# Folding the shared products earlier and reordering copies and adds in two seven-product MLPs

## The edit

It does five things. The shared products of chunks 0 to 2 are added to the quarters by a new `fold`, one quad after each of up tiles 1 to 4 of the last chunk; the last chunk's own shared bank is read straight into the quarters by two operations; `restore` is then one operation instead of four. `shared` loses its rotated index. ScalarE's `quad_high` copies of the first quad are all issued ahead of the hidden copies of the same up tile (before, some came behind them). `low_taps(0)` moves ahead of two squares and now waits for `folded`, and `low_taps(1)` moves from the convolution phase into the MLP's end. GpSimd's adds of squares 1 and 2 come ahead of all low parts of quad 2.

```diff
@@ -267,7 +267,7 @@
         TL = at("TL", A, 40 * KB, [P, H_RING, 8, HALF_S], F32R)
         H11, H12, H21, H22, H_T1, H_T3, H_T4, H_T2 = range(8)
         even_kept = tmp[:, 1]
-        shared_at = at("shared", A, 80 * KB, [P, QUADS, 2, HALF_S])
+        shared = at("shared", A, 80 * KB, [P, QUADS, 2, HALF_S])
         t_sums = sqb[:].rearrange("p c n -> p (c n)")
 
         Q2H = at("Q2H", A, 0, [P, HEADS, S], F32R)
@@ -374,7 +374,7 @@
         sums_hi, sums_lo = sem("sums_hi"), sem("sums_lo")
         quad_sums, quad_hi, quad_lo, side_lo = sem("quad_sums"), sem("quad_hi"), sem("quad_lo"), sem("side_lo")
         products_made, products_read = sem("products_made"), sem("products_read")
-        restored = sem("restored")
+        restored, folded = sem("restored"), sem("folded")
         last_m_hi, last_m_lo = sem("last_m_hi"), sem("last_m_lo")
         gate_z, gate_s = sem("gate_z"), sem("gate_s")
         u_done, uh_done, ul_done = sem("u_done"), sem("uh_done"), sem("ul_done")
@@ -502,10 +502,6 @@
             return raw[:, n % RING, 4 * half:4 * half + 4].rearrange("p s m -> p (s m)")
 
         SUM_A, SUM_B = PS[:, STAT], PS[:, RB]
-
-        def shared(u):
-
-            return shared_at[:, (u + 1) % QUADS]
 
         def read_bank(T0, j):
 
@@ -736,14 +732,12 @@
                             quad_lows(n0, u)
                         lo_range(n0 + 2 * quads, n0 + 2 * quads + RING)
                 add_output(job, 0)
-                quad_lows(n0, 1)
-                quad_lows(n0, 2, (A11, A12))
-                add_output(job, 1)
-                quad_lows(n0, 2, (A22,))
-                add_output(job, 2)
-                lo_range(n0 + 2 * quads, n0 + 2 * quads + 1)
-                add_output(job, 3)
-                add_output(job, 4)
+                for u in range(1, quads):
+                    quad_lows(n0, u)
+                    if u == quads - 1:
+                        lo_range(n0 + 2 * quads, n0 + 2 * quads + 1)
+                    add_output(job, 2 * u - 1)
+                    add_output(job, 2 * u)
                 lo_range(n0 + 2 * quads + 1, after + 1)
                 add_output(job, KT - 3)
                 add_output(job, KT - 2)
@@ -1197,20 +1191,15 @@
                     n0, _, quads = down_block(layer, c)
                     for t in range(1 if c else 0, CHUNK):
                         n = up_block(layer, c, t)[0]
-                        h = 2 * (n - n0 + RING)
-                        if h == 0 or h == 2:
-                            quad_high(n0, h)
-                        elif h < 0 and (c or t >= 4):
+                        if n >= n0 - RING:
+                            quad_high(n0, 2 * (n - n0 + RING))
+                            quad_high(n0, 2 * (n - n0 + RING) + 1)
+                        elif c or t >= 4:
                             hi(n + RING)
                         if t % 2:
                             hidden_odd(c, t)
                         else:
                             hidden_even(c, t)
-                        if h == 0 or h == 2:
-                            quad_high(n0, h + 1)
-                        elif h == 4:
-                            quad_high(n0, 4)
-                            quad_high(n0, 5)
                         if c == NCHUNK - 1 and t == 1:
                             sc.wait_ge(restored, KT // 2 * layer + 1)
                             sc.activation(parts(TH, LAST_M, H11, 2), M[:, KT - 1], ACT.Copy).then_inc(last_m_hi, 1)
@@ -1225,14 +1214,16 @@
                 square_m(0)
                 for h in range(8, 2 * PRODUCTS + 1):
                     quad_high(n0, h)
+                if layer == 0:
+                    sc.wait_ge(dw_low_done, 1)
+                    sc.wait_ge(folded, 1)
+                    low_taps(0)
                 square_m(1)
                 square_m(2)
                 for h in range(2 * PRODUCTS + 1, 3 * PRODUCTS):
                     quad_high(n0, h)
                 if layer == 0:
-                    sc.wait_ge(dw_low_done, 1)
-                    sc.wait_ge(restored, 2)
-                    low_taps(0)
+                    low_taps(1)
                 n = n0 + 2 * quads
                 hi(n)
                 square_m(3)
@@ -1283,7 +1274,7 @@
                         first = TAPS - POOL_TAPS + t
                         sc.activation(dst, U[:, j % 2, first:first + S], ACT.Copy,
                                       scale=col("w_dw", j * TAPS + first)).then_inc(products_done, 1)
-                    if j < KT - 1:
+                    if 1 <= j < KT - 1:
                         low_taps(j + 1)
             hi_range(done, BLOCK0["pw2"] + 4)
 
@@ -1820,23 +1811,36 @@
                     v.wait_ge(products_read, r)
                     d, bank = quarters(u), PS[:, read_bank(T0, j)]
                     whole = in_halves(bank)
+                    first, second = [whole[:, i:i + 1].broadcast_to((P, 2, HALF_S)) for i in range(2)]
                     if layer == c == u == j == 0:
                         v.wait_ge(dw_low_done, 1)
-                    out = (shared(u), d[:, 0:2], d[:, 2:4], d[:, 1:4:2])[j]
-                    x = whole[:, 0:1].broadcast_to((P, 2, HALF_S)) if j == 3 else whole
+                    if j == 0 and c == NCHUNK - 1:
+                        step(tt(d[:, 0:4:3], d[:, 0:4:3], first, ALU.add))
+                        out, x = d[:, 2:4], second
+                    else:
+                        out = (shared[:, u], d[:, 0:2], d[:, 2:4], d[:, 1:4:2])[j]
+                        x = first if j == 3 else whole
                     if c == 0 and j < 3:
                         v.tensor_copy(out, x).then_inc(products_read, 1)
                     else:
                         tt(out, out, x, ALU.add).then_inc(products_read, 1)
 
+                def fold(u, done):
+
+                    v.wait_ge(products_read, done)
+                    d = quarters(u)
+                    for i, out in enumerate((d[:, 0:4:3], d[:, 2:4])):
+                        ins = tt(out, out, shared[:, u, i:i + 1].broadcast_to((P, 2, HALF_S)), ALU.add)
+                        if u == 2 and i == 1:
+                            sig(ins, folded, layer + 1)
+                        else:
+                            step(ins)
+
                 def restore(u, done):
 
                     v.wait_ge(products_read, done)
-                    d, e = quarters(u), shared(u)
-                    step(tt(d[:, 0:4:3], d[:, 0:4:3], e[:, 0:1].broadcast_to((P, 2, HALF_S)), ALU.add))
-                    tt(d[:, 2], d[:, 3], d[:, 2], ALU.subtract)
-                    step(tt(d[:, 3], d[:, 3], e[:, 1], ALU.add))
-                    tt(d[:, 1], d[:, 3], d[:, 1], ALU.subtract).then_inc(restored, 1)
+                    d = quarters(u)
+                    tt(d[:, 1:3], d[:, 3:4].broadcast_to((P, 2, HALF_S)), d[:, 1:3], ALU.subtract).then_inc(restored, 1)
 
                 for c in range(NCHUNK):
                     last = c == NCHUNK - 1
@@ -1862,6 +1866,8 @@
                         if t == 4:
                             quad_sum(n0, 0, S1)
                             quad_sum(n0, 0, S2)
+                        if last and t <= 4:
+                            fold((t + 2) % 4, READS * QUAD0[n0])
                         if last and t == 1:
                             restore(KT // 2 - 1, READS * QUAD0[n0])
                     if last:
```

## The computation

```python
def squared_relu_mlp(h, w1, w2):
    return jnp.square(jax.nn.relu(h @ w1)) @ w2

def first_block(x, ...):
    for i in range(DEPTH):                      # DEPTH = 2
        ...                                     # i = 0: attention and short convolution; i = 1: conformer_conv
        x = x + rms_norm(m, g[1])
        h = rms_norm(x, g[2])
        x = x + rms_norm(squared_relu_mlp(h, mlp_w1[i], mlp_w2[i]), g[3])
    return x                                    # x: 512 x 1024, d_ff = 4096
```

## Baseline

| | before |
|---|---|
| time, median of 3 runs | 1758.58 us (1756.3 to 1763.45) |
| profiled execution: its own time, its span | 1756.3 us, 1754.5 us |
| PE busy | 1720.8 us (98%) |
| VectorE, ScalarE, GpSimd busy | 62%, 44%, 54% |
| granted TensorE clock, mean | 0.993 |
| chain that ended last | PE 85%, DVE 7%, ACT 3%, POOL 2% |

### One profiled run, no edit

How to read it: one execution, slowest core, us unless ns; L and a number is a source line. 1 busy time by engine, 2 the same in 40 slices (tenths; PEclk the granted TensorE clock), 3 DMA queues, 4 the chain that set the end, 5 groups by cost and what they waited for, 6 DMA issues and landing times.

```text
span 1754.5 us, 25884 instructions
## 1 busy us (share of the span) xinstructions
PE 1720.8 (98%) x9327; PEld 1483.3 (85%) x9327; DVE 1091.6 (62%) x1693; ACT 774.9 (44%) x1301; POOL 952.4 (54%) x583
## 2 busy tenths in 40 slices
PE   8999999999999998999999999999999999999999
PEld 6887888989898877878898989889888888888887
DVE  6458657776768779856776676877766244444200
ACT  6338545344434556554534343455367332222221
POOL 3457546555555668755655555666445544444442
PEclk9999999999999899999999999999999999999999
DMA  5532121423132213122142313222210232222232
GB/s 185 138 99 61 37 73 61 145 73 133 61 132 85 85 48 109 60 85 96 61 145 72 127 66 133 85 84 73 98 39 25 84 107 97 96 96 96 99 105 72
DMA packets 46103, 158.84 MB, mean 91 GB/s; under 512 B 5744, under 2 KB 6000, under 8 KB 46000
## 3 DMA queue, kind: packets, MB, share of 16 engines
q1 hardware_dynamic: 46000, 157.45, 26.8%
HBM read 153.10 MB, written 2.10 MB: 88 GB/s over the span
## 4 chain that ended last, share of the span: by engine, by line
PE 85%; DVE 7%; ACT 3%; POOL 2%; issue 2%; DMA 1%; SPq 0%; DVEq 0%; ACTq 0%; POOLq 0%
PE PS L2197 24%; PE PS L2199 24%; PE PS L2198 24%; PE PS L2266 2%; DVE PS L1459 1%; PE PS L2302 1%; PE PS L2297 1%; PE PS L2298 1%; DVE PS L1451 1%; PE PS L2207 1%; PE PS L2459 1%; DMA raw<-weights 1%; DVE sqb L1451 1%; POOL TL L713 1%; POOL wl L628 1%
## 5 line engine op out<-in xcount | busy, mean ns | idle before, releaser
L2198 PE MATMUL PS<-XLR,wh 128*128 128x512 f32 x1216 | 474.2, 390 | 0.0
L638 POOL TENSOR_TENSOR wl<-raw,wh 128x1024 fp32r<-128x1024 f32 x92 | 223.4, 2430 | 260.0 <-ACT wh L1430 120.8
L628 POOL TENSOR_TENSOR wl<-raw,wh 128x1024 fp32r<-128x1024 f32 x109 | 262.8, 2417 | 179.7 <-ACT wh L891 179.7
L2197 PE MATMUL PS<-XHR,wh 128*128 128x512 f32 x888 | 348.7, 393 | 6.5 <-POOL wl L779 6.1
L2199 PE MATMUL PS<-XHR,wl 128*128 128x512 f32 x888 | 346.7, 390 | 0.0
L891 ACT ACTIVATE wh<-raw 128x1024 fp32r<-128x1024 f32 x171 | 179.4, 1056 | 284.8 <-PE PS L2199 238.5
L2198 PEld LDWEIGHTS PS<-XLR,wh 128*128 128x128 f32 x1216 | 229.0, 188 | 46.9
L2197 PE MATMUL PS<-TH,wh 128*128 128x256 f32 (+1 forms) x872 | 250.5, 287 | 1.1 <-DVE M L1828 1.0
L2198 PE MATMUL PS<-TL,wh 128*128 128x256 f32 (+1 forms) x872 | 250.2, 287 | 0.0
L2199 PE MATMUL PS<-TH,wl 128*128 128x256 f32 (+1 forms) x872 | 250.1, 287 | 0.0
L2197 PEld LDWEIGHTS PS<-XHR,wh 128*128 128x128 f32 x888 | 167.4, 189 | 41.9 <-POOL wl L779 6.6
(11 more groups left out here) (372 smaller groups left out, 3418.5 us busy)
## 6 DMA issues: line engine op xcount, KB each, us to landing
raw<-weights SPq DMA_DIRECT2D x287, 512.0 KB, 3.3
X<-x_t SPq DMA_DIRECT2D x8, 256.0 KB, 7.4
out_t<-X SPq DMA_DIRECT2D x8, 256.0 KB, 4.3
KH<-rope_h SPq DMA_DIRECT2D x4, 128.0 KB, 5.2
KL<-rope_l SPq DMA_DIRECT2D x4, 128.0 KB, 5.4
QH<-XHR SPq DMA_DIRECT2D x16, 32.0 KB, 2.0
QL<-XLR SPq DMA_DIRECT2D x16, 32.0 KB, 2.0
pos_i<-positions SPq DMA_DIRECT2D x1, 256.0 KB, 9.2
```

The costliest lines, as they stand in the source:

```text
L628: pool.tensor_tensor(wl[:, WPOS[n]], raw[:, n % RING], wh[:, WPOS[n]].bitcast(F32), ALU.subtract).then_inc(w_lo, 1)
L638: pool.tensor_tensor(wl[:, s], raw[:, j], wh[:, s].bitcast(F32), ALU.subtract).then_inc(w_lo, 1)
L2197: pe.matmul(out, wa, xa, start=start, stop=False)
L2198: pe.matmul(out, wa, xb, start=False, stop=False)
```

## A guess before measuring

TensorE, busy 98% of the span, was taken to bound the kernel. A gain of 7.3 + 4.1 = 11.4 us at the MLP ends, less 2 us for new waits, gave about 9.5 us net: 1749 us, range 1744 to 1757 us.

## Measured

The edit cost 0.79% of the run time.

| | before | after |
|---|---|---|
| time, median | 1760.64 us (4 runs) | 1773.62 us (4 runs, 1771.93 to 1777.75) |
| ratio, 95% interval | | 1.0079 [1.0059, 1.0097] |
| span of the profiled execution | 1754.5 us | 1769.8 us |
| TensorE busy, mean granted clock | 1720.8 us, 0.993 | 1724.3 us, 0.988 |

What follows compares the result with a forecast made beforehand.

Steps and rivals of the forecast that it cites:

- Step 1: Ends of both MLPs: gap before the first sum of squares shrinks to 0 to 1 us, 6.2 us per boundary, gain 11.4 us.
- Step 2: Last chunk's up tiles: VectorE has room for the operations moved out of the MLP's end; squares 2 to 4 us earlier.
- Step 3: S2's copy ahead of tile 6's hidden copies: pair 2.1 us later, 17 us if reaching TensorE in eight chunks, about 1764 us.
- Step 4: Small new waits, such as those from the reordered GpSimd adds and the folds: 2 us taken off the gain.
- The fear of the reordered GpSimd adds: GpSimd's reordered adds might cause small new waits, part of the 2 us taken off the gain.

## Review

### Why the prediction was wrong

The change made the kernel slower by 0.8% (1.0079 [1.0059, 1.0097], median 1773.62 us beside 1760.64 us), where 1749 us, about 10 us less, was forecast.

**The main cause.** The operands of the down products came late. VectorE stood waiting for ScalarE's hidden copies, and in the last chunk it had the folds to do as well. So TensorE, which waits almost nowhere in the MLPs before, got 17.2 us of new waits and a lower clock behind some. Two parts of the change did it, about equally. The first is the new order of ScalarE's copies: with it undone the changed kernel took 1.0004 of the time before, 0.75% less than with it. The second is the folds: with seven of eight operations in each MLP left out, which gives incomplete outputs, it took 0.9992. With both out it took 0.9932 [0.9915, 0.9949], about the gain that was forecast.

**Step 1, the ends of the two MLPs: the right mechanism, a size that came out with some luck.** The prediction had the gaps at the ends of the MLPs shrink to 0 to 1 us and each end take 6.2 us, 11.4 us less in all. They took 5.5 us each instead of 13.5 and 10.3 us, about 12.9 us less. VectorE's timeline shows the shortened restoring. Before the change this was the last of its four operations:

```profile
589.66 0.43 DVE L1451 TENSOR_TENSOR M<-M 128x256 f32<-128x256 f32 x1
```

After it, these are the last read and the one operation that is left:

```profile
598.05 0.69 DVE L1442 TENSOR_TENSOR M<-M,PS 128x512 f32<-128x512 f32 x1 [0.75 <-PE PS L2205]
598.78 1.31 DVE L1442 TENSOR_TENSOR M<-M 128x512 f32<-128x512 f32 x1
```

It ends at 600.09, 3.9 us before TensorE is through with its products; before the change the last of the four ended at 590.09 and the products at 590.11. From there to the end of GpSimd's last add it is 3.5 us in both kernels (to 593.55 and 603.59), so the shorter restoring, and not the new order of GpSimd's adds, closed the gap. The lower clock that had followed the gap went with it: the granted clock in this end was 0.62 before (590.1 to 603.6) and is 1.00 after (603.9 to 609.4).

The luck is in the last operation. It took 1.31 us in both MLPs of the changed kernel, where GpSimd's weight subtraction began 0.9 us before the last read. In the kernel without the folds and with the old order of copies, which has no new waits, that subtraction began together with the read in the first MLP, and the same operation took 2.17 us:

```profile
587.76 2.17 DVE L1447 TENSOR_TENSOR M<-M 128x512 f32<-128x512 f32 x1
```

A gap of 0.60 us came back there, and 0.16 us in the second MLP, and the ends took 6.3 and 7.3 us. There the ends gave 10.2 us, somewhat less than was forecast. The operation took 1.31 us also with only the order undone, where the last chunk still waits 4.3 us, and 1.69 to 2.64 us in all four kernels whose last chunk waits 1.07 us or less. So part of what the ends of the changed kernel gave seems owed to its waits, which let GpSimd get ahead of VectorE.

**Step 2, "VectorE has room in the last chunk's up tiles": wrong.** The folds were taken as operations that fit into idle time. The view by tile gives their durations, min, median and max in ns:

```profile
L1442 DVE TENSOR_TENSOR M<-M,shared x16: 681/1666/1836, 524.9 to 1126.4; 128x512 f32<-128x512 f32 x16
```

Eight of them in each MLP took 10.9 us (pairs of 3.52, 2.47, 3.53 and 1.41 us in the first MLP). With the 0.69 us of the restore that still stands there this is 11.6 us, against 4.1 us for the one restore that stood there before: 7.56 us more. They are stretched where GpSimd runs. A pair of folds and GpSimd's operation of that moment, each from its own timeline:

```profile
524.92 3.52 DVE L1442 TENSOR_TENSOR M<-M,shared 128x512 f32<-128x512 f32 x2
...
548.96 1.41 DVE L1442 TENSOR_TENSOR M<-M,shared 128x512 f32<-128x512 f32 x2
```

```profile
524.90 2.99 POOL L709 TENSOR_TENSOR TL<-sqb,TH 128x512 fp32r<-128x512 f32 x2 [0.59 <-ACT TH L1175]
...
546.39 1.30 POOL L686 TENSOR_TENSOR wl<-raw,wh 128x512 fp32r<-128x512 f32 x1 [0.91 <-ACT wh L1155]
```

The pair at 524.92 overlaps GpSimd's work for 2.97 of its 3.52 us; the pair at 548.96 starts after GpSimd's operation is over (547.69) and takes 0.7 us for each. The Trainium skill, page "SBUF — State Buffer", section "Who interferes with whom", says that a VectorE instruction with two SBUF inputs contends with a GpSimd instruction that reads SBUF; this trace agrees, with 1.76 us against 0.70 us for one fold operation.

A tile's matmuls on TensorE take 5.45 us, and VectorE's own work for a tile, with its waits for ScalarE, already took most of it. Before the change, from the restore in up tile 1 to up tile 7 of the last chunk, VectorE waited for TensorE only at these three places:

```profile
532.30 0.69 DVE L1451 TENSOR_TENSOR tmp<-PS,r2m 128x512 f32<-128x512 f32 x1 [0.17 <-PE PS L2199]
...
543.18 0.69 DVE L1451 TENSOR_TENSOR tmp<-PS,r2m 128x512 f32<-128x512 f32 x1 [0.76 <-PE PS L2199]
...
548.62 0.69 DVE L1451 TENSOR_TENSOR tmp<-PS,r2m 128x512 f32<-128x512 f32 x1 [1.50 <-PE PS L2199]
```

This is 2.43 us of room for 7.56 us of new work, so as an estimate 5.1 us should be left over when the chunk ends. With the order undone and all folds kept, TensorE waited 0.65 and 3.65 us, 4.3 us together. With five of eight fold operations, which took 7.0 us, the same sum leaves 1.2 us, and TensorE waited 1.07 us; with one it leaves nothing, and TensorE had no wait.

**Step 3, the counter-case of the prediction: the right mechanism, sized by the wrong chunk.** S1 and S2 are the first two sums of weights of a chunk's first quad; VectorE makes them, and ScalarE copies their high parts. The prediction named the copy of S2 going ahead of the hidden copies as its strongest way to a slower kernel: read from the last chunk, 2.1 us, 17 us if all eight chunks paid it. It gave any slower outcome a chance of only 0.07. ScalarE's timeline in chunk 0 after the change shows it:

```profile
294.34 0.60 ACT L1155 ACTIVATE wh<-PS 128x512 fp32r<-128x512 f32 x1 [4.45 <-DVE PS L1442]
294.83 0.59 ACT L1172 ACTIVATE TH<-PS 128x512 fp32r<-128x512 f32 x1
...
300.40 0.60 ACT L1155 ACTIVATE wh<-PS 128x512 fp32r<-128x512 f32 x1 [2.02 <-DVE PS L1442]
300.90 0.59 ACT L1164 ACTIVATE TH<-PS 128x512 fp32r<-128x512 f32 x1
301.38 0.60 ACT L1167 ACTIVATE tmp<-PS 128x512 f32<-128x512 f32 x1
```

ScalarE waits for VectorE's sum of weights, and VectorE's next work waits for ScalarE's hidden copies that stand behind it. Its own timeline has these waits:

```profile
295.46 0.43 DVE L1442 TENSOR_TENSOR sqb<-PS,tmp 128x256 f32<-128x256 f32 x1 [1.22 <-ACT TH L1172]
...
302.01 0.69 DVE L1442 TENSOR_TENSOR TL<-PS,TH 128x512 fp32r<-128x512 f32 x1 [1.70 <-ACT tmp L1167]
```

In the kernel before VectorE had no idle time at all from 290 to 306 in chunk 0, so nothing took the two waits up. GpSimd, which makes the last operand of the first down products, had to wait for what they delayed, and TensorE waited for GpSimd, 3.13 us:

```profile
307.33 2.98 POOL L709 TENSOR_TENSOR TL<-sqb,TH 128x512 fp32r<-128x512 f32 x2 [6.11 <-ACT TH L1175]
```

In chunks 1 and 2 TensorE had no wait: there the 1.5 us for which VectorE had stood idle ahead of up tile 7 took the wait for S2's copy up. In the last chunk the folds had used that idle time up, so there the order added to the folds, 5.4 us of waits against 4.3 us. With the new order alone in the kernel before, TensorE waited in chunk 0 of each MLP and nowhere else, and the kernel took 1.0051 [1.0035, 1.0068], 10.6 us more and not 17 us. The prediction had looked at one chunk and taken it for all. It also named only S2's copy: in the changed kernel without folds, putting S2's copy alone back took the wait in chunk 0 from 3.12 us to 1.32 us, which is S1's share.

**Step 4, 2 us taken off "for small new waits": the term that was mis-sized.** It was 17.2 us of waits and about 7 us of lower clock behind the last chunk's waits (3.6 us in the first MLP and 3.7 us in the second: 50.9 us instead of 41.8 us from the last down tile's start to the last product, less 5.4 us of waits), against 12.9 us won at the ends. The fear of the reordered GpSimd adds was groundless: with order and folds undone they stayed in, as did the moved `low_taps`, and no chunk had a new wait.

### What to carry to other kernels

When work moves from an end, where it is seen, into a busy stage, count the helper engine's idle time in that very stage up to the tile that is waited for, in every kind of chunk (first, middle, last), and take the moved operations at the length that they have beside the other engine's traffic. An in-order engine's copy put ahead of one that a second engine waits for is only free if its input is ready: if that input comes from this second engine, both stand. Where a change has a gaining and a losing part, take them apart: here the gain alone, 0.9932 in a kernel that leaves most folds out, was hidden behind two losses. How much of it a complete kernel could keep, with the old order and the folds in a better place, no run shows.

### What the runs showed of the hardware beyond what was expected

The clock does not follow a wait's length alone. In the changed kernel the granted clock stayed at 1.00 after the wait of 3.13 us in chunk 0 of the first MLP (305 to 325 us), where the next matmul took 0.39 us, and also after 3.17 us in the second (885 to 905 us). After 3.12 us in the same place of the second MLP, in the kernel with the new order and no folds, it was 0.85:

```profile
878.00:900.00 22.00, 21.58 (x158) 21.58 (x159) 19.37 (x29) 9.88 (x18) 11.01 (x10) 0.85 0.26 97
```

Why these differ is open. Likewise two ends of an MLP with the same gap of 3.27 us had fillers of 3.21 us (the kernel before) and 4.59 us (the new order alone). Short gaps show it too: after 0.60 us the ten fillers took 2.57 us (old order of copies, one of eight fold operations), after 0.48 us they took 4.03 us (old order, five of eight), each at the end of the first MLP.
